# Hybrid encoder layer: sums by whole-array blocks of values and twos, one denominator row per head inverted by way of transfers

## The chip, the cores and the metric

The kernel runs on all 8 cores of one Trainium2 chip, each core on one of the 8 batch entries, with no exchange between them. The metric is device time in microseconds of the slowest core, for one execution.

## The reference

```python
h = rmsnorm(x, pre_norm); parts = h @ w_in          # S 2048, D 1024, 11264 columns
# A: three groups (dilation 1, 4, 16), 8 heads of 64, keys within +-64 in each residue class
out_a = sum_g softmax(lse)_g * attention_g          # = sum_g numerator_g / sum_g denominator_g
# B: 8 heads of 64, 32 x 64 grid, neighbourhood 8 rows x 16 columns, learned bias
out_b = softmax(q k * 64**-0.5 + bias) @ v
# C: 4 heads of 128 into 256 memory tokens
out_c = softmax(q km * 128**-0.5) @ vm
# merge: gates[b] = sigmoid(logits + merge_bias)
y = sum_b gates[b] * ((out_b_ * silu(g_b)) @ w_branch_b)
out = x + rmsnorm(y @ w_out, post_norm)
```

No maximum is subtracted in the kernel. Each branch needs numerators (probabilities times values) and denominators (sums of probabilities), and then numerator / denominator x gate. The kernel sums with twos and not ones, since silu(g) = g (1 + tanh(g/2)) / 2.

## The kernel before, in words

Everything is held with features on partitions and tokens along the free dimension. `Sched` (L28) records each instruction on its engine in the order in which the Python code runs, and adds waits by keys of what is read and written. So each engine works its list strictly in program order, and SyncE (SP) its DMAs. Weights come by GpSimd's DMAs into a ring of ten slots (`WQ`).

The stages on one core are: the normalisation of x with the first projections (to about 105 us), branch A in twelve windows counted from 0 (`run_window`, L801; to about 505 us), a seam, branches B and C in 16 groups (L1081 on; to about 826 us), the merge (L1121 on, to about 1080 us) and the output projection.

A window of A handles a pair of heads (two times 64 rows) of one dilation in 4 or 8 steps. A step takes scores of both heads into two banks (`s_part`, L735), the exponential on ScalarE (L744), the mask on VectorE (L748) and, two steps later, the sums (`pv_part`, L788). Between them stand "dense" chunks: projections for the next window (`mm_group`, L414, eight matmuls of 512 columns) with their rotary parts. `evict` (L768, L771) adds the two sum banks `NB` (bank 0, numerators) and `DB` (bank 1, denominators) to `accn` and `accd` in SBUF. Group order makes a pair of heads complete four times: after windows 4, 5, 10 and 11. Then `fin_chunks` (L496) makes the gate by a projection, and `half` (L524) takes the reciprocal of the denominators on VectorE, 256 columns at a time (L528). These wait in a list `dveq`, from which the steps take one at a time.

A group of B and C is one head pair and one block of 512 tokens of B (five items) and 0, 1 or 2 items of C, 96 items in all. An item takes scores (L1009; C: L1054) into the same two banks, the exponential (L1015; C: L1059), the product with the bias table (L1022, B only), and two items later the sums (L1033; C: L1065 and L1068). The dense chunks are spread over the items. `fin` (L974) closes a block: ScalarE copies `DB` out (L978), VectorE multiplies `NB` with the gate (L980), and two half reciprocals go into `dveq` (L985); GpSimd does the last product (L988). The sums by V and by twos use 64 columns of the array for each head, at rows 0 to 63 and 64 to 127 of a bank:

```python
for (bank, lhs) in ((NB, None), (DB, twos)):
    for k_, (t, u0, n, s0, off) in enumerate(st):
        for h in range(2):
            lt = vB[:, t, (2 * jj + h) * 64:(2 * jj + h + 1) * 64] if lhs is None else lhs[:, 0:64]
            m = pe.matmul(banks[bank][h * 64:(h + 1) * 64, 64 * u0:64 * (u0 + n)], lhsT=lt,
```

The bias table is built in 16 halves by `ebr_half` (L640, L644): one buffer `rp` is loaded by SP, ScalarE takes its exponential in place, GpSimd multiplies it into the table, and only then the next half is loaded.

At the seam A to B, which is straight-line code, the last four gate chunks of A, the eight q and k projections of B's first pair and four bias halves stand one behind the other. At the end of B and C all engines but TensorE pass a barrier.

## Time and profile before

| | us |
|---|---|
| median of 2 runs | 1179.79 |
| lowest and highest run | 1151.01, 1208.58 |
| the profiled execution, time | 1153.93 |
| the profiled execution, span of its slowest core (core 3) | 1152.4 |
| spans of the 8 cores | 1138.9 to 1152.4 |

The profile is of one execution, core 3. Busy time is the time in which at least one instruction of an engine ran. A wait names the instruction whose end released it. "Granted clock" 1.00 is 2.4 GHz of TensorE, and 0.5 is 1.2 GHz; a mean between them is a mixture of the two. Matmuls are pipelined, so their durations overlap: the distance between two starts says what one costs.

### The profile page before, as it was taken

To read this page: it belongs to the slowest core of one execution; us is meant where nothing else is said; L and a number is where in the kernel's file an instruction comes from. 1 tells how busy PE (TensorE), PEld (TensorE's weight loads), DVE (VectorE), ACT (ScalarE), POOL (GpSimd) and SP (SyncE) were. 2 spreads that over 40 slices of the span, in tenths; PEclk is the share of its full clock that TensorE was granted. 3 is DMA by queue.
4 is the path that set the end of the run, shared out by engine and by line. 5 is a ranking of instruction groups with operands and counts; after the bars stand their busy time and mean duration, and the time that the engine had idled before them with its cause. 6 is when DMAs were issued, how large, how long until landed. Compare 5 with 4: busy or idle time off the path is not lost.

```text
span 1152.4 us, 19234 instructions; the slowest of 8 cores (1138.9 to 1152.4 us)
## 1 busy us (share of the span) xinstructions
PE 1009.1 (88%) x6256; PEld 496.4 (43%) x6256; DVE 659.4 (57%) x821; ACT 508.8 (44%) x763; POOL 380.3 (33%) x334
## 2 busy tenths in 40 slices
PE   3479999999889999888889988877799999999993
PEld 2244655554455554543344432322244444444441
DVE  4376457568773778564867776777622222222356
ACT  4365654433346444434655554534232222222564
POOL 0146143335454434555421111111243334333100
PEclk9799999999999999898999998989899999999997
DMA  9789021120231303823210113100440407000287
GB/s 236 169 133 111 5 38 19 19 38 2 31 44 17 40 1 39 115 39 55 43 33 4 19 19 55 19 1 1 55 56 1 56 1 98 14 1 1 86 255 262
DMA packets 66080, 64.27 MB, mean 56 GB/s; under 512 B 2688, under 2 KB 59008, under 8 KB 65920
## 3 DMA queue, kind: packets, MB, share of 16 engines
q0 software_dynamic: 55200, 30.41, 22.1%
q1 hardware_dynamic: 10784, 32.64, 9.2%
q8 instruction: 53, 0.87, 0.3%
q14 instruction: 43, 0.35, 0.1%
HBM read 85.06 MB, written 8.39 MB: 81 GB/s over the span
## 4 chain that ended last, share of the span: by engine, by line
PE 68%; DVE 11%; DMA 8%; issue 6%; ACT 4%; POOL 2%; SPq 0%; DVEq 0%; ACTq 0%; POOLq 0%
PE psall L414 33%; PE psall L335 22%; PE psall L735 3%; PE psall L788 3%; DVE t L985 3%; PE psall L1033 3%; DMA xs<-x 2%; DMA accn<-x 2%; DVE pA L1022 2%; DMA rp<-rpbg 2%; PE psall L488 1%; PE psall L1009 1%; DMA out<-on 1%; DVE tF L528 1%; DMA ring<-w_in 1%
## 5 line engine op out<-in xcount | busy, mean ns | idle before, releaser
L414 PE MATMUL psall<-hT,ring 128*128 128x512 bf16 x1536 | 378.9, 391 | 17.5 <-DMA ring<-w_in 12.7
L414 PEld LDWEIGHTS psall<-hT,ring 128*128 128x128 bf16 x1536 | 143.5, 100 | 201.6 <-issue 62.6
L335 PE MATMUL psall<-hT,ring 128*128 128x512 bf16 x768 | 183.1, 382 | 3.9 <-DVE tF L980 2.7
L1157 DVE TENSOR_TENSOR tt<-psall,sg 128x512 f32<-128x512 f32 x96 | 66.2, 691 | 180.5 <-ACT sg L1146 173.2
L1146 ACT ACTIVATE sg<-psall,mb_sb 128x512 f32<-128x512 f32 x96 | 65.8, 688 | 176.1 <-PE psall L335 176.1
L414 PE MATMUL psall<-ring,hT 128*128 128x256 bf16 x1024 | 133.4, 280 | 7.6 <-ACT vA L436 4.8
L480 DVE TENSOR_TENSOR t<-psall,multi 128x512 f32<-128x512 f32 x96 | 66.0, 687 | 99.4 <-ACT multi L475 73.9
L414 PEld LDWEIGHTS psall<-ring,hT 128*128 128x128 bf16 x1024 | 107.2, 116 | 36.4 <-issue 18.8
L492 POOL TENSOR_TENSOR qT<-t,t 128x512 bf16<-128x512 f32 x48 | 65.0, 1355 | 158.3 <-DVE t L490 131.1
L335 PEld LDWEIGHTS psall<-hT,ring 128*128 128x128 bf16 x768 | 75.4, 98 | 96.2 <-issue 7.0
L985 DVE RECIPROCAL t<-t 128x256 f32<-128x256 f32 x64 | 109.7, 1734 | 1.6 <-ACT t L978 0.5
L744 ACT ACTIVATE pA<-psall 128x896 bf16<-128x896 f32 (+1 forms) x80 | 77.9, 974 | 61.5 <-PE psall L735 47.7
L475 ACT ACTIVATE multi<-psall 128x512 bf16<-128x512 f32 x96 | 57.4, 598 | 95.9 <-PE psall L414 93.6
L1015 ACT ACTIVATE pA<-psall 128x1024 bf16<-128x1024 f32 (+3 forms) x80 | 73.3, 916 | 40.4 <-PE psall L1009 38.1
L492 POOL TENSOR_TENSOR kT<-t,t 128x512 bf16<-128x512 f32 x48 | 66.9, 1398 | 63.0 <-DVE t L490 62.9
L1022 DVE TENSOR_TENSOR pA<-pA,multi 128x1024 bf16<-128x1024 bf16 (+4 forms) x112 | 68.1, 618 | 32.9 <-ACT pA L1015 29.4
L748 DVE TENSOR_TENSOR pA<-pA,multi 128x896 bf16<-128x896 bf16 (+1 forms) x80 | 61.7, 771 | 39.5 <-ACT pA L744 39.5
L1160 POOL TENSOR_TENSOR uu<-tt,tt 128x512 f32<-128x512 f32 x32 | 40.5, 1267 | 114.1 <-DVE tt L1157 114.1
L490 DVE TENSOR_TENSOR t<-psall,multi 128x512 f32<-128x512 f32 x96 | 64.9, 680 | 0.2 <-DVE t L490 0.2
L105 POOL DMA_DIRECT2D ring<-w_in x44 | 40.2, 918 | 61.9 <-DMA accn<-x 29.4
L1033 PE MATMUL psall<-pA,vA 128*64 128x512 bf16 (+4 forms) x224 | 31.4, 323 | 31.7 <-DVE pA L1022 27.8
L528 DVE RECIPROCAL tF<-accd 128x256 f32<-128x256 f32 x32 | 55.9, 1747 | 5.2 <-POOL za L531 4.4
(103 smaller groups left out, 1216.1 us busy)
## 6 DMA issues: line engine op xcount, KB each, us to landing
ring<-w_in POOLq DMA_DIRECT2D x44, 512.0 KB, 8.3
xs<-x SPq DMA_DIRECT2D x16, 512.0 KB, 6.0
out<-on SPq DMA_DIRECT2D x16, 512.0 KB, 3.8
accn<-x SPq DMA_DIRECT2D x8, 512.0 KB, 12.4
accd<-x SPq DMA_DIRECT2D x8, 512.0 KB, 12.2
rp<-rpbg SPq DMA_DIRECT2D x16, 224.0 KB, 2.6
ring<-w_mem POOLq DMA_DIRECT2D x4, 512.0 KB, 7.5
ring<-w_out POOLq DMA_DIRECT2D x4, 512.0 KB, 17.8
```

Source lines behind the costliest of these rows:

```text
L335: m = pe.matmul(banks[bank_i][0:ncols, 0:n_], lhsT=wv[:, c, col0:col0 + ncols], rhs=r, start=(c == 0), stop=(c == nchunk - 1))
L414: m = pe.matmul(banks[bank][:, cols], lhsT=lhs_fn(c), rhs=rhs_fn(c), start=(c == 0), stop=(c == 7))
L480: sch.op("dve", lambda e: e.tensor_tensor(out=t1s[i1][:, :], in0=banks[bx][:, :], in1=ropeC[:, sl], op=ALU.mult), reads=[bkey(bx), ("ropeC ...
L492: sch.op("pool", lambda e: e.tensor_tensor(out=dst[:, sl], in0=t1[:, :], in1=t2[:, :], op=ALU.add), reads=[("t1", i1), ("t2", i2)], writes ...
L528: sch.op("dve", lambda e: e.reciprocal(out=tF[:, o:o + 256], in_=accd[:, jj, s2]), reads=[("accd", jj)], writes=["tF"])
L744: sch.op("act", lambda e: e.activation(out=p[:, :, lo:hi], in_=sv, func=AF.Exp, scale=0.125), reads=[bkey(SB), bkey(SB + 1)], writes=[("p" ...
L985: sch.op("dve", lambda e: e.reciprocal(out=tD[:, o:o + 256], in_=tD[:, o:o + 256]), reads=[kD], writes=[kD])
L1015: sch.op("act", lambda e: e.activation(out=p[:, :, 0:ncol], in_=sv, func=AF.Exp, scale=0.125), reads=[bkey(SB), bkey(SB + 1)], writes=[("p ...
L1022: sch.op("dve", lambda e: e.tensor_tensor(out=pv_, in0=pv_, in1=ev, op=ALU.mult), reads=[("p", ip), ("ebr", 2 * pair), ("ebr", 2 * pair + ...
L1033: m = pe.matmul(banks[bank][h * 64:(h + 1) * 64, 64 * u0:64 * (u0 + n)], lhsT=lt, rhs=p[:, h, off:off + 64 * n], start=(si == 0 and k_ == ...
L1146: sch.op("act", lambda e: e.activation(out=sgs[b][:, :], in_=banks[b][:, :], func=AF.Sigmoid, bias=mb_sb[:, b * 8 + nch:b * 8 + nch + 1]), ...
L1157: sch.op("dve", lambda e: e.tensor_tensor(out=tts[b][:, :], in0=banks[3 + b][:, :], in1=sgs[b][:, :], op=ALU.mult), reads=[bkey(3 + b), (" ...
```

## The change

1. The value tiles `vA` grow from 256 to 384 columns: for each head pair v of head 0, 64 columns of the constant 2, v of head 1. A 128-column slice is then [v0, twos] or [twos, v1], and one whole-array matmul for each head gives numerators and denominators together: head 0 into bank `NB` (numerators in rows 0 to 63, denominators below), head 1 into bank `DB` the other way round. `accn` and `accd` are mixed in the same way. C keeps its own products.
2. Since all 64 denominator rows of a head are equal, one row is enough. `fin_start` (A) and `fin` (B, C) send one row for each head by DMA into a small tile over 64 or 128 partitions, VectorE takes the reciprocal of 4, 8 or 32 columns, and by way of the DRAM scratch `scr` it is read back spread over the partitions. `later(n, fn)` and `tick` put these steps off by so many items (B, C: reciprocal and write one item on, read back two, last product four).
3. `fin` of B copies two rows on ScalarE (1 x 512 each) and multiplies twice on VectorE (64 x 512); C copies one row. `fin_chunks` of A multiplies twice on 64 partitions on VectorE and once on GpSimd.
4. The seam A to B goes: the q and k projections and three more bias halves stand in window 11, the last gate chunks of A in groups 1 and 2 of B. The barrier after B and C goes, and keys take its place.
5. Buffers: gates use one temporary and not two, C's queries two and not four, DMA descriptors half of the reserved space.

```diff
-    nc = bass.Bass("TRN2", target_bir_lowering=False)
+    nc = bass.Bass("TRN2", target_bir_lowering=False, dynamic_dma_scratch_size=8192)
...
-    vA_cms = [sb("vA", [128, 16, 256], BF16) for _ in range(2)]
+    vA_cms = [sb("vA", [128, 16, 384], BF16) for _ in range(2)]
     vAs = [c_.__enter__() for c_ in vA_cms]
+    vvs = [v_[:, :, :].rearrange("p t (j k d) -> p (t j) k d", j=2, d=64) for v_ in vAs]
...
+        sch.op("dve", lambda e: e.memset(vvs[0][:, :, 1, :], 2.0), writes=[("v2", 0)])
...
-        def dve_flush(keep=0):
-            while len(dveq) > keep:
-                dveq.pop(0)()
+        evq = []
+
+        def later(n, fn):
+            evq.append([n, fn])
+
+        def tick():
+            for x_ in evq:
+                x_[0] -= 1
+            due = [x_ for x_ in evq if x_[0] <= 0]
+            for x_ in due:
+                evq.remove(x_)
+            for x_ in due:
+                x_[1]()
...
+                for h in range(2):
+                    r_ = slice(64 * h, 64 * h + 64)
+                    sch.op("dve", lambda e: e.tensor_tensor(out=accn[r_, jj, sl], in0=accn[r_, jj, sl],
+                                                            in1=accd[r_, jj, sl], op=ALU.mult),
...
+        def fin_start(jj):
+            sch.dma("sp", out=rgB[0:64, :], in_=accn[64:65, jj, :].rearrange("o (p f) -> o p f", f=32),
+                    reads=[("accn", jj)], writes=[("rgB", 0)], semkey="gB0")
...
+            later(1, mid)
+            later(2, back)
...
+                        for (s_, t_) in its:
+                            kt, q0, nq, scol, segs = steps[s_][t_]
...
+                            for h in range(2):
+                                v0 = 192 * jj + 64 * h
+                                m = pe.matmul(banks[(NB, DB)[h]][:, bc:bc + n], lhsT=vA[:, kt, v0:v0 + 128],
...
-                for n in range(5):
+                for tb in range(4):
+                    dense += [qkB_chunk(0, 0, tb), qkB_chunk(0, 1, tb)]
+                for n in range(8):
                     dense.insert(4 * n + 3, ebr_half)
...
+            if two:
...
+                sch.inherit(kN + (0,), kN)
+                dcopy(NB, 64)
+                nmul(DB, 64)
+                dcopy(DB, 0)
+                nmul(NB, 0)
...
+            def mid():
+                sch.op("dve", lambda e: e.reciprocal(out=rg, in_=rg), reads=rk, writes=rk)
+                sch.dma("sp", out=scr[i, 0:nd_].rearrange("(p f) -> p f", p=128), in_=rg, reads=rk,
+                        writes=[("scr", i)], semkey="sC%d" % i)
...
+            later(2, mid)
+            later(3, back)
+            later(5, last)
...
+            if gi in (1, 2):
+                for tb in (2 * gi - 2, 2 * gi - 1):
+                    ch = fin_chunks(1, 1, tb, True)
+                    dense.append(lambda c_=ch: (c_[0](), c_[1]()))
...
         drain_pv(0)
-        dve_flush()
-        sch.barrier(pe=False)
+        settle()
```

Three places show what stands where. First TensorE in group 0 of B, from one projection to the next, before (L1033 are the sums, `vA` the values, L1054 scores of C):

```order
L414 MATMUL psall<-hT,ring_8 128x512 x8
L1033 MATMUL psall<-pA,vA 64x384 x2
L1033 MATMUL psall<-pA,vA 64x64 x2
L1033 MATMUL psall<-pA,twos 64x384 x2
L1033 MATMUL psall<-pA,twos 64x64 x2
L1054 MATMUL psall<-memT,kmT 128x512 x2
L414 MATMUL psall<-hT,ring_8 128x512 x8
```

and now (L1114 are the sums, L1135 the scores of C):

```order
L420 MATMUL psall<-hT,ring_8 128x512 x8
L1114 MATMUL psall<-pA,vA 128x384 x2
L1114 MATMUL psall<-pA,vA 128x64 x2
L1135 MATMUL psall<-memT,kmT 128x512 x2
L420 MATMUL psall<-hT,ring_8 128x512 x8
```

The two products by `twos` are gone, and the products by `vA` have 128 columns of weights and not 64. Second, VectorE around the first two endings (`fin`) of group 0, before (L980 is the product with the gate, L985 the half reciprocals, L1022 the bias product, L595 a gate):

```order
L980 TENSOR_TENSOR t_32<-psall,accd 128x512
L985 RECIPROCAL t_31<-t_31 128x256
L1022 TENSOR_TENSOR pA<-pA,multi 128x1024
L595 SCALAR_TENSOR_TENSOR accd<-t_28,psall 128x512
L980 TENSOR_TENSOR tF<-psall,accn 128x512
L985 RECIPROCAL t_31<-t_31 128x256
L985 RECIPROCAL t_30<-t_30 128x256
L1022 TENSOR_TENSOR pA<-pA,multi 128x2x448
L1022 TENSOR_TENSOR pA<-pA,multi 128x2x64
L985 RECIPROCAL t_30<-t_30 128x256
```

and now (L1026 and L1039 are the products with the gate, L1053 the small reciprocals, L1104 the bias product, L630 a gate):

```order
L1026 TENSOR_TENSOR t_31<-psall,accd 64x512 x2
L1104 TENSOR_TENSOR pA<-pA,multi 128x1024
L630 SCALAR_TENSOR_TENSOR accd<-t_28,psall 128x512
L1039 TENSOR_TENSOR t_32<-psall,accn 128x512
L1053 RECIPROCAL rgC<-rgC 128x8
L1104 TENSOR_TENSOR pA<-pA,multi 128x2x448
L1104 TENSOR_TENSOR pA<-pA,multi 128x2x64
L1053 RECIPROCAL rgC<-rgC 128x4
L1104 TENSOR_TENSOR pA<-pA,multi 128x2x384
L1104 TENSOR_TENSOR pA<-pA,multi 128x2x128
```

The four half reciprocals of 256 columns became one of 8 and one of 4, each one item behind its ending, and the first ending has two products on 64 partitions. Third, TensorE at the end of window 11, where the seam begins, before (L788 sums of A, L414 projections; the row of `hT,ring_3` to `ring_9` repeats up to the first scores of B, L1009):

```order
L788 MATMUL psall<-pA,vA 64x256 x2
L788 MATMUL psall<-pA,vA 64x128 x2
L788 MATMUL psall<-pA,twos 64x256 x2
L788 MATMUL psall<-pA,twos 64x128 x2
L788 MATMUL psall<-pA,vA 64x64 x2
L788 MATMUL psall<-pA,twos 64x64 x2
L414 MATMUL psall<-hT,ring_3 128x512 x8
L414 MATMUL psall<-hT,ring_8 128x512 x8
L414 MATMUL psall<-hT,ring_9 128x512 x8
L414 MATMUL psall<-hT,ring_3 128x512 x8
```

and now (L823 sums of A, L420 projections, L1091 scores of B):

```order
L420 MATMUL psall<-hT,ring_9 128x512 x8
L420 MATMUL psall<-hT,ring_8 128x512 x8
L420 MATMUL psall<-hT,ring_9 128x512 x8
L823 MATMUL psall<-pA,vA 128x128 x2
L823 MATMUL psall<-pA,vA 128x256 x6
L823 MATMUL psall<-pA,vA 128x128 x2
L1091 MATMUL psall<-qT,kT 128x512 x2
L420 MATMUL psall<-hT,ring_10 128x512 x8
L823 MATMUL psall<-pA,vA 128x64 x2
L1091 MATMUL psall<-qT,kT 128x512 x2
```

The q and k projections (`ring_8`, `ring_9`) stand inside the window, no gate chunk (`ring_3`) of the last pair stands there, and scores of B begin ahead of A's last sums.

## Rows read from the trace of the kernel before

**Rows 1.** Page, part 1: engine, busy us (share of span), instructions.
```profile
PE 1009.1 (88%) x6256; PEld 496.4 (43%) x6256; DVE 659.4 (57%) x821; ACT 508.8 (44%) x763; POOL 380.3 (33%) x334
```

**Rows 2.** Windows: stretch, length, busy us (count) by engine, granted clock, DMA.
```profile
105.00:460.00 355.00, 334.04 (x2524) 185.88 (x2522) 236.81 (x315) 165.31 (x235) 150.81 (x117) 1.00 0.20 26
...
500.00:545.00 45.00, 37.18 (x185) 15.17 (x184) 26.59 (x28) 16.36 (x27) 24.22 (x27) 0.89 0.34 55
...
545.00:830.00 285.00, 236.85 (x1420) 96.84 (x1417) 203.04 (x230) 148.07 (x206) 62.05 (x59) 0.95 0.18 25
...
830.00:1080.00 250.00, 248.84 (x1150) 112.44 (x1148) 69.37 (x99) 67.11 (x97) 91.89 (x77) 1.00 0.21 26
```

**Rows 3.** Waits of PE, 545 to 830 us: total us, times, longest.
```profile
PE psall L1033 <- DVE pA L1022: 27.8, 19, 3.0
PE psall L1065 <- DVE tF L980: 4.9, 5, 1.2
PE psall L1065 <- DVE t L980: 3.5, 3, 1.5
PE psall L1009 <- ACT pA L1015: 3.2, 3, 1.2
PE psall L335 <- DVE tF L980: 2.7, 1, 2.7
PE psall L1033 <- ACT pA L1015: 2.5, 2, 1.2
...
PE psall L1033 <- DVE t L980: 1.2, 1, 1.2
```

**Rows 4.** Groups by form: busy us, mean ns | idle before, releaser.
```profile
L985 DVE RECIPROCAL t<-t 128x256 f32<-128x256 f32 x64 | 109.7, 1734 | 1.6 <-ACT t L978 0.5
...
L1015 ACT ACTIVATE pA<-psall 128x1024 bf16<-128x1024 f32 x52 | 53.2, 1023 | 15.1 <-PE psall L1009 13.9 <-DVE t L985 1.2
...
L978 ACT ACTIVATE t<-psall 128x512 f32<-128x512 f32 x32 | 19.0, 594 | 16.3 <-POOL accd L988 12.0 <-PE psall L1068 4.3
...
L980 DVE TENSOR_TENSOR t<-psall,accd 128x512 f32<-128x512 f32 x8 | 5.5, 690 | 18.4 <-PE psall L1033 18.4
```

**Rows 5.** Timeline of PE: start us, us, instruction (547 to 554 us).
```profile
547.88 1.90 PE L414 MATMUL psall<-hT,ring 128*128 128x512 bf16 x8
549.62 0.59 PE L1065 MATMUL psall<-pA,vm 128*128 128x512 bf16 x2
550.05 0.59 PE L1068 MATMUL psall<-pA,twos 128*128 128x512 bf16 x2
550.58 0.39 PE L1009 MATMUL psall<-qT,kT 64*128 64x448 bf16 x4
550.90 1.90 PE L414 MATMUL psall<-hT,ring 128*128 128x512 bf16 x8
552.74 0.41 PE L1033 MATMUL psall<-pA,vA 128*64 128x512 bf16 x2
552.98 0.38 PE L1033 MATMUL psall<-pA,twos 128*64 128x512 bf16 x2
553.29 0.39 PE L1009 MATMUL psall<-qT,kT 64*128 64x384 bf16 x4
```

**Rows 6.** DMA issues: count, KB each, median us to landing.
```profile
accn<-x SPq DMA_DIRECT2D x8, 512.0 KB, 12.4
...
rp<-rpbg SPq DMA_DIRECT2D x16, 224.0 KB, 2.6
```

**Rows 7.** Timeline of ACT, POOL and PE: start us, us, idle before.
```profile
484.18 0.58 ACT L640 ACTIVATE rp<-rp 128x448 f32<-128x448 f32 x1 [6.69 <-DMA rp<-rpbg]
...
484.89 2.43 POOL L644 TENSOR_TENSOR multi<-rp,colm 128x448 bf16<-128x448 f32 x3 [3.90 <-ACT rp L640]
...
826.87 3.57 PE L335 MATMUL psall<-hT,ring 128*128 128x512 bf16 x8 [2.73 <-DVE tF L980]
...
838.42 1.89 PE L335 MATMUL psall<-hT,ring 128*128 128x512 bf16 x8 [1.16 <-ACT sg L1146]
```

More of the change, by code:

```diff
@@ L242, in build @@
     out = nc.dram_tensor("out", [S, D], F32, kind="ExternalOutput").ap()
+    scr = nc.dram_tensor("scr", [5, 4096], F32, kind="Internal").ap()
     sch = Sched(nc)
@@ L436, in f @@
                     sch.op("act", lambda e: e.activation(
[L437 to L438 removed]
+                        out=vvs[slot][:, 4 * kp:4 * kp + 4, 0:3:2, :],
+                        in_=banks[b][:, :].rearrange("p (u h d) -> p u h d", u=4, d=64), func=AF.Copy),
                         reads=[bkey(b)], writes=[("vA", slot, kp)])
@@ new lines, in c1 @@
+                sch.op("pool", lambda e: e.tensor_tensor(out=za[:, 2 * hf + jj, sl], in0=accn[:, jj, sl],
+                                                         in1=t1[:, :], op=ALU.mult),
+                       reads=[("nr", jj, tb, 0), ("nr", jj, tb, 1), ("t1", i1)], writes=[("za", 2 * hf + jj, tb)])
+                if tb == 3:
+                    nr = [("nr", jj, t_, h) for t_ in range(4) for h in range(2)]
+                    sch.inherit(("accn", jj), ("accn", jj), ("rB", jj), *nr)
+                    sch.inherit(("accd", jj), ("accd", jj), ("rA", jj), *nr)
@@ L1028, in fpv @@
                         def fpv(pe):
-                            for (bank, lhs) in ((NB, None), (DB, twos)):
-                                for k_, (t, u0, n, s0, off) in enumerate(st):
-                                    for h in range(2):
-                                        lt = vB[:, t, (2 * jj + h) * 64:(2 * jj + h + 1) * 64] if lhs is None else lhs[:, 0:64]
-                                        m = pe.matmul(banks[bank][h * 64:(h + 1) * 64, 64 * u0:64 * (u0 + n)], lhsT=lt,
-                                                      rhs=p[:, h, off:off + 64 * n],
-                                                      start=(si == 0 and k_ == 0), stop=(last and k_ == len(st) - 1),
-                                                      skip_group_check=True)
+                            for k_, (t, u0, n, s0, off) in enumerate(st):
+                                for h in range(2):
+                                    v0 = 192 * jj + 64 * h
+                                    m = pe.matmul(banks[(NB, DB)[h]][:, 64 * u0:64 * (u0 + n)], lhsT=vB[:, t, v0:v0 + 128],
+                                                  rhs=p[:, h, off:off + 64 * n],
+                                                  start=(si == 0 and k_ == 0), stop=(last and k_ == len(st) - 1),
+                                                  skip_group_check=True)
                             return m
-                        sch.op("pe", fpv, reads=sorted({("vA", hf, t // 2) for (t, _, _, _, _) in st}) + [("p", ip), "twos"],
+                        sch.op("pe", fpv, reads=sorted({("vA", hf, t // 2) for (t, _, _, _, _) in st}) + [("p", ip), ("v2", hf)],
                                writes=[bkey(NB), bkey(DB)])
                         if last:
-                            fin(zb[:, pair, 512 * b:512 * b + 512], ("zb", pair, b))
+                            fin(zb[:, pair, 512 * b:512 * b + 512], ("zb", pair, b), True)
                     return mask, pv
@@ L1121, in build, with was @@
     yT = sb("yT", [128, 8, S], BF16).__enter__()
+    def was(*names):
+        return [k for k in sch.state if isinstance(k, tuple) and k[0] in names]
+    for nch in range(8):
+        for tb in range(4):
+            sch.inherit(("yT", nch, tb), *was("vA", "v2", "qT", "qz"))
+    for b in range(3):
+        sch.inherit(("wbr", b), *was("qT", "qz", "kT"))
+        sch.inherit(("sg", b), *was("kT", "ebr", "qT", "qz"))
+        sch.inherit(("tt", b), *was("kT", "ebr"))
+    sch.inherit("uu", *was("kT", "ebr"))
     zs = (za, zb, zc)
```

186 lines of the change are left out of this document (106 added, 80 removed).

## The prediction, made before the change was run

> **What bounds the kernel now.** I read the page's busy shares first, then the windows, then the waits of TensorE in the window that loses most, then single rows. TensorE is busy for 88% of the span [rows 1], so the question is where its other 12% lies and whether the change reaches it. The windows answer [rows 2]: from 830 to 1080 us (the merge) it is idle for 1.2 us at full clock, and nothing there can be won. From 105 to 460 us (branch A) it is idle for 21 of 355 us. From 545 to 830 us (branches B and C) it is idle for 285 - 236.9 = 48 us, and its mean clock is 0.95: some 28 us ran at the lower level, 1.2 instead of 2.4 GHz, after such gaps. From 500 to 545 us (the seam A to B) it is idle for 7.8 us at 0.89. So stage B/C, with its seams, is where a change can pay.
>
> In that stage TensorE waits for VectorE: 27.8 + 4.9 + 3.5 + 2.7 + 1.2 = 40.1 us [rows 3]. The 19 waits of 27.8 us are for the mask product (L1022), itself a short instruction; it is late since VectorE works its list in order and two reciprocals stand ahead. One half reciprocal takes 1.73 us, and there are 64, 109.7 us [rows 4], more than half of VectorE's 203 us in the stage [rows 2].
>
> **The change, part by part.**
>
> *Values and twos in one weight block.* It removes 640 of 6256 matmul instructions (all the `twos` products of A and B). A reader who counts instructions would expect half of that work to go. The timeline says no [rows 5]: the pair of 64-column products by V starts at 552.74 us, the pair by twos 0.24 us later, the scores 0.31 us after that. So two 64-column matmuls of 512 columns run beside each other in the time of one, four take 0.55 us. Two whole-array ones (L1068, 550.05 to 550.58 us) take 0.53 us up to the next scores. Streaming time is equal. What goes is a change of array shape: eight projections take 1.84 us up to the start of a 64-column product and 1.74 us up to a whole-array one [rows 5]. That is 0.10 us for each of 80 steps of A and 80 of B, 16 us together. Ends: 0 (where TensorE waits anyway) and 160 x 0.12 = 19.
>
> *The reciprocals of B and C.* 64 x 1.73 = 110 us leave VectorE. Added are 16 x 2 products on 64 partitions in place of 16 on 128; time goes by the 512 columns, so 16 x 0.69 = 11 us more [rows 4], and 32 reciprocals of 4 or 8 columns. The trace has none of that width; it lies between a thousandth of a half reciprocal's 1.73 us and that itself, and I take 0.2 us, by its column count: 6 us. VectorE falls from 203 to about 110 us of the stage, and the cause of the 40.1 us of waits is gone. Three things come back. First, scores use one pair of banks, so scores, exponential (1.02 us [rows 4]) and next scores follow each other. In 17 of 96 items no projection stands between; there TensorE has only the 0.55 us of products, and waits 1.02 - 0.55, with two hand-overs that I set at 0.1 us each about 0.65 us: 11 us. Today VectorE's waits cover this. Second, both sum banks must be read before the next products: two products of 0.69 us on VectorE, and two copies of 0.59 us on ScalarE for one before [rows 4]. The next product comes one item later, 285 / 96 = 3.0 us on average; I take 5 us over 32 endings. Third, VectorE now waits for a transfer ahead of each small reciprocal; 4 us, see the rivals. Net 40 - 20 = 20 us. Ends: 0 and 36.
>
> *The clock.* 0.05 x 285 = 14 us of the stage are lost to the lower level [rows 2]. The gaps that remain are mostly under 1 us, where the removed ones reach 3.0 us [rows 3]. I take 10 of the 14.
>
> *Branch A's endings.* Three of four lie inside windows of A. Each drops eight half reciprocals (8 x 1.73 = 14 us of VectorE [rows 4]) and adds eight products on 64 partitions (5.5 us by the 0.69 us row). TensorE's waits here are short, 21 us in all [rows 2]. I take 3 us; ends 10 and, if the transfers hold VectorE up, -5.
>
> *The seam A to B.* The eight q and k projections move into window 11, and the last gate projections into groups 1 and 2 of B; TensorE's work is the same, no reciprocals stand in between. Idle time and low clock give at most 7.8 + 0.11 x 45 = 12.8 us [rows 2]. Against it stands the bias table: eight of its 16 halves are now asked for inside window 11, five before, all through one buffer, and ScalarE waits for its landing in program order, once for 6.69 us [rows 7]. Net 5 us, ends 13 and -12.
>
> *The seam B to merge.* Without the barrier ScalarE's sigmoids no longer wait for the last reciprocals. The 1.16 us wait goes, and eight projections at 3.57 us fall back to 1.9 [rows 5, 7]: 3 us. The last endings now run some 10 us into the merge, but their columns (token block 3) are read only after three other blocks.
>
> *Gates on one buffer, q of C on two, half of the descriptor scratch, two memsets:* nothing. The gate's temporary is read by VectorE, now lightly loaded; two queries of C are in flight at most; 50 weight loads are spread over the span.
>
> The sum is 16 + 20 + 10 + 3 + 5 + 3 = 57 us, taken from the profiled execution's 1153.9 us (span 1152.4): 1097 us. That execution lies 2.2% under the median of the two runs shown, 1179.8 us, and near the lower of them, so the forecast is for an execution of its kind.
>
> **Rivals.**
>
> *Scores and exponentials become the bound.* Where VectorE no longer waits, ScalarE does: it gains 16 copies, and all go ahead of the next exponential. For it: TensorE waits for exponentials already, 3.2 + 2.5 us [rows 3]. Against: ScalarE is busy for 148 of 285 us [rows 2]. Then half of the 20 us and all of the 10 us stay away: 1097 + 10 + 10 = 1117, and with the seam giving nothing 1122 us.
>
> *The bias table fills window 11.* At the worst landing a half costs 6.69 + 0.58 + 2.43 = 9.7 us [rows 7]; the seven behind the first take 68 us. TensorE's work there is 24 projections (or their like) at 1.74 us and eight steps at 0.9, 49 us: 19 us more, 1116 us. Against it: the median landing is 2.6 us [rows 6].
>
> *Small transfers come late (slower).* Every ending is now a chain: copy a row, scatter it over 64 or 128 partitions, take the reciprocal, write it to memory, read it back spread. There are 36 chains. The reciprocal stands in VectorE's list ahead of a mask that is needed two items later; that leaves three items, 3 x 3.0 us, less 1.4 for the two copies and less 1.0 that I set for the reciprocal and the mask behind it: 6.6 us from issue to landing. The nearest rows are 2.6 us for the bias loads, and 12.4 us for the first loads in the crowd at the start [rows 6]. At 2.6 us nothing is late. Each microsecond over 6.6 costs up to 36 us; at 8.2 us my whole gain is gone, at 9 us the time is 1097 + 36 x 2.4 = 1183 us. Against it: outside window 11 the DMA engines are busy for 18% in this stage [rows 2]. The Trainium skill (DMA: Bandwidth & Descriptors, the table of quick facts) says that pieces under 512 bytes make the engine read, modify and write. The scattered pieces here are 16, 32 and 128 bytes, and no row before shows such a transfer; the rule is what makes this rival more than a name.
>
> *Half the matmuls is half the time.* If the two 64-column tiles did not overlap, 80 + 80 steps would each save 0.24 us more, 38 us: 1059 us. The start times of [rows 5] speak against it.
>
> **How the numbers follow.** Forecast 0.70; scores and exponentials 0.14; bias table 0.06; late transfers 0.07; halved matmuls 0.03. The forecast's own spread runs from 1067 us (the good ends of all but the seams: 3 + 16 + 4 + 7 us more) to 1125 (waits give 8, the clock 4, the seam A to B -5). Range 1067 to 1132 us: it holds the first two rivals with room for both in part, and leaves out late transfers and halved matmuls. A measurement of this kernel tells about 2% from no change, so faster means under 1131 us: 0.88; within 2%, 0.07; slower, 0.05, nearly all of it late transfers.
>
> **What would show it.** Right: stage B/C some 40 us shorter and its clock near 1.0; waits for the mask near nothing; short waits of scores for exponentials, 10 us or more; whole-array products at 0.53 us for 512 columns, projections ahead of them at 1.74. Wrong: VectorE waiting for the gathered row for more than 2 us each time, TensorE waiting for masks behind it, window 11 much longer than its 49 us of work, or products at half their time.

## The result, and the profile after

The changed kernel takes 1188.1 us (median of 11 runs; the kernel before, timed beside it on the same chip, 1152.4 us). The ratio is 1.032, with a 95% interval from 1.029 to 1.036. The forecast of 1097 us, with a range up to 1132, was wrong in its sign. (Some runs of every kernel are disturbed and reach into medians; the ratios below leave them out and are the numbers to compare.) The profiled execution took 1188.1 us, and its slowest core spans:

```profile
span 1186.8 us, 18471 instructions; the slowest of 8 cores (1156.9 to 1186.8 us)
...
PE 1002.7 (84%) x5616; PEld 503.3 (42%) x5616; DVE 538.6 (45%) x811; ACT 516.2 (43%) x779; POOL 360.0 (30%) x318
```

Beside [rows 1], TensorE lost 640 matmuls as announced and VectorE got much lighter; yet the span grew, and the eight cores now differ by 30 us. Work went away and waiting came. The windows of the same stages on core 3 (columns: window, length, busy time and instructions of each engine, granted clock, share of the DMA engines, GB/s) answer [rows 2]; the later stages are shifted by 30 us:

```profile
105.00:460.00 355.00, 322.91 (x2084) 185.32 (x2083) 211.41 (x300) 158.38 (x226) 134.09 (x103) 0.96 0.23 31
500.00:545.00 45.00, 37.96 (x209) 18.38 (x208) 19.75 (x33) 21.42 (x34) 20.18 (x23) 0.92 0.19 39
545.00:860.00 315.00, 253.33 (x1289) 108.68 (x1288) 124.40 (x231) 163.47 (x232) 67.20 (x66) 0.93 0.40 55
860.00:1110.00 250.00, 236.22 (x1082) 106.31 (x1081) 62.85 (x91) 61.92 (x90) 91.84 (x77) 0.97 0.20 28
```

In B and C TensorE is idle for 315 - 253 = 62 us (48 before) though VectorE is busy for 124 instead of 203 us. The merge, which had no gap before, has 14 us of them. The waits of TensorE in B and C answer [rows 3] (columns: us in total, times, longest):

```profile
PE psall L1114 <- DVE pA L1104: 14.6, 7, 5.7
PE psall L1146 <- DVE t L1026: 9.4, 4, 3.9
PE psall L1146 <- DVE t L1039: 8.3, 3, 3.5
PE psall L1091 <- ACT pA L1097: 7.0, 10, 1.5
PE psall L336 <- DVE rgC L1053: 5.6, 1, 5.6
PE psall L1114 <- DVE t L1026: 4.8, 2, 3.8
PE psall L1114 <- DVE rgC L1053: 4.5, 2, 2.5
```

The mask (L1104) is still late, now 7 times instead of 19, but by up to 5.7 us. Ahead of it in VectorE's list stands the small reciprocal (L1053), which waits for the gathered row. The waits of VectorE and of SP's queue over the whole span say so:

```profile
DVE tt L1252 <- POOL uu L1255: 26.4, 4, 21.6
DVE rgC L1053 <- DMA rgC<-memT: 22.7, 6, 8.2
```

```profile
SPq L50 <- DMA scr<-rgC: 119.3, 27, 10.7
```

SP, which issues every link of every chain in program order, stands for 119 us in front of the landing of `scr<-rgC`, the write of the reciprocals to memory: whatever stands behind in its list, the next row's gather too, goes out late. The end of the last group, in time order (start, us, then the idle time ahead in brackets), for SP, GpSimd, VectorE and TensorE:

```profile
845.61 0.33 SPq L105 DMA_DIRECT2D scr<-rgC  x1
853.28 1.10 SPq L105 DMA_DIRECT2D memT<-scr  x2
854.54 0.94 SPq L105 DMA_DIRECT2D scr<-rgC  x2
866.27 0.32 SPq L105 DMA_DIRECT2D t<-scr  x1
```

```profile
866.52 1.25 POOL L1068 TENSOR_TENSOR accd<-t,memT 128x512 bf16<-128x512 f32 x1 [20.94 <-DMA memT<-scr]
```

```profile
878.07 1.29 DVE L1252 TENSOR_TENSOR tt<-psall,sg 128x512 f32<-128x512 f32 x2 [21.57 <-POOL uu L1255]
```

```profile
863.23 1.89 PE L336 MATMUL psall<-hT,ring 128*128 128x512 bf16 x8
878.90 1.86 PE L336 MATMUL psall<-za,ring 128*128 128x512 bf16 x4 [13.78 <-DVE tt L1252]
880.56 3.62 PE L336 MATMUL psall<-hT,ring 128*128 128x512 bf16 x8
```

The write issued at 845.61 lets the reads behind it go only at 853.28. The landing of those reads is what ends GpSimd's wait of 20.9 us. Two more writes, issued at 854.54, hold the next read back until 866.27, 11.7 us. The merge's own products stand behind GpSimd's waiting ones, and TensorE waits 13.8 us and then runs eight matmuls at the lower clock (3.62 us where 1.89 is the rule).

A's endings have a second form of it. SP, VectorE and TensorE at the first one (window 5):

```profile
265.01 0.52 SPq L105 DMA_DIRECT2D accn<-scr  x1
```

```profile
272.66 1.41 DVE L540 TENSOR_TENSOR accn<-accn,accd 64x512 f32<-64x512 f32 x2 [3.71 <-DMA accn<-scr]
```

```profile
274.94 5.28 PE L420 MATMUL psall<-hT,ring 128*128 128x512 bf16 x12 [5.64 <-DVE t L498]
```

The spread read lands 7.65 us after its issue. VectorE stands in front of the product with it, the rotary products (L498) behind that hold the projections' banks, TensorE waits 5.64 us, and 12 matmuls then take 5.28 us where 12 at full clock take 2.76.

The stages in numbers, in us. For the first scores of each window or group, the merge's first projection, the output's first and the end, the median moment over the eight cores of the profiled execution is taken; a stage is the distance between two such moments. It shows where a difference lies better than any one core. The scatter is not small everywhere: in the changed kernel groups 9 to 15 take from 131 to 158 us on its eight cores, and window 11 with group 0 takes from 77 to 81 us in kernels that leave it alone.

```
                     before changed    e1    e2    e3    e4    e5    e9   e11   e14
A windows 0-4         158.0   154.6 154.1 154.6 154.5 158.4 154.4 154.0 153.5 154.0
A windows 5-7         115.8   133.0 132.3 120.8 121.2 132.7 120.4 120.1 132.9 120.4
A windows 8-10         91.1    88.8  88.8  88.9  88.8  91.0  88.8  88.8  88.8  88.8
window 11, group 0     87.2    76.7  80.4  79.1  79.0  82.7  80.4  77.2  77.3  77.7
groups 1-3             53.6    68.2  65.1  68.4  64.1  68.0  62.7  63.6  62.7  59.8
groups 4-8             78.5    76.6  76.2  76.1  76.1  78.6  77.1  77.1  76.6  76.9
groups 9-11            49.3    55.2  45.4  50.1  42.1  52.3  44.0  45.1  46.3  42.4
groups 12-15           97.2    97.6  77.2  92.2  78.1  95.3  77.8  79.4 108.2  81.2
merge                 252.4   263.6 256.9 263.7 249.0 264.0 257.0 256.4 260.9 252.5
last stage             67.2    71.8  70.6  71.6  67.9  71.1  72.4  71.5  74.6  70.2
```

Changed against before: 6 us gained in A's quiet windows, 17 lost in windows 5 to 7, 10.5 gained at the seam, 14.6 lost in groups 1 to 3 (which took over four gate projections from the seam), 6 lost in groups 9 to 11, 11 at the merge, 5 in the last stage.

### The profile page after: what moved, and what is told of

It reads as the page before. It is cut to its first block, busy times and chain, and to the rows that moved or that the text cites. A ratio compares the mean times of both kernels' runs of the same rounds, so it can differ in the third digit from the quotient of the medians.

```text
span 1186.8 us, 18471 instructions; the slowest of 8 cores (1156.9 to 1186.8 us)
## 1 busy us (share of the span) xinstructions
PE 1002.7 (84%) x5616; PEld 503.3 (42%) x5616; DVE 538.6 (45%) x811; ACT 516.2 (43%) x779; POOL 360.0 (30%) x318
## 4 chain that ended last, share of the span: by engine, by line
PE 58%; DMA 22%; DVE 6%; issue 5%; ACT 4%; POOL 3%; SPq 2%; DVEq 0%; ACTq 0%; POOLq 0%
PE psall L420 27%; PE psall L336 20%; DMA scr<-rgC 7%; PE psall L771 3%; DMA xs<-x 3%; PE psall L823 2%; DMA rgC<-memT 2%; DMA rp<-rpbg 2%; DMA accn<-x 2%; SPq L105 2%; PE psall L1114 1%; PE psall L506 1%; DMA accn<-scr 1%; DVE accn L540 1%; POOL multi L679 1%
## 5 line engine op out<-in xcount | busy, mean ns | idle before, releaser
L420 PE MATMUL psall<-hT,ring 128*128 128x512 bf16 x1536 | 388.9, 398 | 30.0 <-DVE t L498 12.9
L420 PEld LDWEIGHTS psall<-hT,ring 128*128 128x128 bf16 x1536 | 144.8, 101 | 220.7 <-issue 87.2
L336 PE MATMUL psall<-hT,ring 128*128 128x512 bf16 x768 | 185.3, 385 | 5.6 <-DVE rgC L1053 5.6
L420 PE MATMUL psall<-ring,hT 128*128 128x256 bf16 x1024 | 131.5, 277 | 4.6 <-ACT vA L454 4.6
L420 PEld LDWEIGHTS psall<-ring,hT 128*128 128x128 bf16 x1024 | 106.6, 115 | 33.3 <-issue 16.4
L498 DVE TENSOR_TENSOR t<-psall,multi 128x512 f32<-128x512 f32 x96 | 66.2, 690 | 109.6 <-ACT multi L493 98.7
L1104 DVE TENSOR_TENSOR pA<-pA,multi 128x1024 bf16<-128x1024 bf16 (+4 forms) x112 | 62.1, 557 | 65.2 <-ACT pA L1097 61.4
L1114 PE MATMUL psall<-pA,vA 128*128 128x512 bf16 (+4 forms) x224 | 46.0, 312 | 24.1 <-DVE pA L1104 14.6
L771 PE MATMUL psall<-qT,kT 64*128 64x256 bf16 (+2 forms) x384 | 49.3, 356 | 19.4 <-POOL kT L510 12.2
L105 POOL DMA_DIRECT2D ring<-w_in x44 | 40.1, 917 | 53.2 <-DMA accn<-x 30.0
L1292 PE MATMUL psall<-ring,yT 128*128 128x512 bf16 x256 | 55.4, 379 | 0.0
```

The costliest lines, as they stand in the source:

```text
L105: self.eng[e].dma_start(out=out, in_=in_).then_inc(d[0], 16)
L336: m = pe.matmul(banks[bank_i][0:ncols, 0:n_], lhsT=wv[:, c, col0:col0 + ncols], rhs=r, start=(c == 0), stop=(c == nchunk - 1))
L420: m = pe.matmul(banks[bank][:, cols], lhsT=lhs_fn(c), rhs=rhs_fn(c), start=(c == 0), stop=(c == 7))
L498: sch.op("dve", lambda e: e.tensor_tensor(out=t1s[i1][:, :], in0=banks[bx][:, :], in1=ropeC[:, sl], op=ALU.mult), reads=[bkey(bx), ("ropeC ...
L771: m = pe.matmul(banks[SB + h][:, scol:scol + nq], lhsT=kT[h * 64:(h + 1) * 64, k0:k0 + dil * 127 + 1:dil], rhs=qT[h * 64:(h + 1) * 64, qq: ...
L1104: sch.op("dve", lambda e: e.tensor_tensor(out=pv_, in0=pv_, in1=ev, op=ALU.mult), reads=[("p", ip), ("ebr", 2 * pair), ("ebr", 2 * pair + ...
```

## The experiments

Landing times by the size of the pieces, from the DMA records of all eight cores (median, least, most; us from issue), to which several verdicts refer:

```
write of C's reciprocals  128 pieces of 16 bytes (changed)   4.88  2.33 13.61
                           64 pieces of 32 bytes (e1)        2.94  1.79  7.36
                           32 pieces of 64 bytes (e12)       2.97  1.86  7.84
write of B's reciprocals  128 pieces of 32 bytes (changed)   1.49  1.38  8.77
                          256 pieces of 16 bytes (e8)        3.37  1.54  9.67
spread read of A's, 64 x 8 KB, accn <- scr (changed)     6.74  6.30  8.18
transfers that no edit changed:
write of C's, 64 pieces of 32 bytes (e1)         2.94  1.79  7.36
the same (e8)                                    3.65  2.05 10.27
spread read t <- scr (e1)                        3.26  2.72  7.66
the same (changed)                               4.90  2.74 11.21
```

**e1: C's row in 32-byte pieces.**

```diff
-            rg = rgC[:, i, 0:8 if two else 4]
+            rg = rgC[:, i, 0:8] if two else rgC[0:64, i, 0:8]
...
-                sch.dma("sp", out=rg, in_=src.rearrange("o (p f) -> o p f", f=4), reads=fk,
+                sch.dma("sp", out=rg, in_=src.rearrange("o (p f) -> o p f", f=8), reads=fk,
...
-                sch.dma("sp", out=scr[i, 0:nd_].rearrange("(p f) -> p f", p=128), in_=rg, reads=rk,
+                sch.dma("sp", out=scr[i, 0:nd_].rearrange("(p f) -> p f", f=8), in_=rg, reads=rk,
```

> C's one denominator row goes over 64 partitions x 8 numbers (32-byte pieces) and not over 128 x 4 (16-byte pieces); nothing else is changed. In the trace of the changed kernel the write of C's reciprocals to memory lands in 4.9 us (median of all cores, up to 13.6), that of B's, in 32-byte pieces and twice as large, in 1.5 us. Theory T (16-byte pieces land late, and hold up SP's list, the last products and the start of the merge): landing near 1.5 us, the merge some 9 us shorter, groups 9 to 15 of B/C some 8 us: about 1170 us against 1188. Rival (the crowd in the DMA queues or SP's own order decides, not the piece): landing and time stay, 1183 to 1190 us.

Measured: 1152.2 us, ratio 0.999 (0.998 to 1.001). The edit changes the gather and the write of C's row together, in size and in number of pieces, and is worth 36 us, more than expected: the groups give back 34 (9 to 11 and 12 to 15 most), the merge 7. VectorE's longest wait for a gathered row on core 3 in the groups falls from 8.2 to 4.3 us:

```profile
DVE rgC L1053 <- DMA rgC<-tF: 13.3, 6, 4.3
DVE rgC L1053 <- DMA rgC<-t: 7.6, 4, 3.2
DVE rgC L1053 <- DMA rgC<-memT: 6.5, 3, 2.9
```

**e2: A's chain without its transfers.** The gathers, the write and the two spread reads of `fin_start` are gone.

> All transfers of A's four endings are left out (gathers, write, spread read; the products then use values that were not inverted). Theory T (VectorE waits for the spread read of 2 x 512 KB in front of its rotary products, 5 to 8 us from issue to landing): windows 5 to 7 give back the 17 us that they lost (trace, median of the cores), groups 1 to 3 a little: about 1168 us against 1188. Rival (not the transfer but the gate temporaries, held longer by the new order of products, or the denser second half of the window): 1183 to 1188 us, windows 5 and 6 still near 48 and 52 us.

Measured: ratio 1.015 (1.010 to 1.021). Windows 5 to 7 give back 12 of their 17 us. Against before, 5 us stay there with no transfer at all. Most of the rest that this kernel gains lies in groups 9 to 15, where no chain of A stands and the changed kernel scatters; that part is not explained.

**e3: no chain has transfers.**

> All transfers of all endings of A, B and C are left out (the products use values that were not inverted); matmuls, copies, small reciprocals and products stay. Theory T (the transfers alone turned the gain into a loss): 1105 to 1125 us, near the forecast of 1097. Rival (the moved seam, the single gate temporary and the doubled products and copies cost as much as the reciprocals did): 1140 us or more.

Measured: ratio 0.975 (0.971 to 0.979), lowest run 1121.8 us. This is what the change could give if transfers took no time: 28 us and not 57. The miss is 57 us that did not come and 37 that were lost, 94 in all: some 66 of them go with the transfers, and 28 are there without them. TensorE's waits in the groups (545 to 800 us) of this kernel:

```profile
PE psall L1127 <- DVE t L1020: 11.2, 5, 4.0
PE psall L1072 <- ACT pA L1078: 7.5, 10, 1.5
PE psall L1095 <- DVE t L1020: 5.8, 3, 3.8
PE psall L1127 <- DVE rgC L1043: 3.7, 3, 1.3
...
PE psall L1127 <- DVE t L1033: 1.5, 1, 1.5
```

L1127 and L1095 are the next sums, of C and B; L1020 and L1033 are VectorE's products that empty the sum banks at an ending of B and of C. These waits take 11.2 + 5.8 + 1.5 = 18.5 us, the scores behind the exponentials 7.5.

Two of them are longer than the others, 4.0 and 3.8 us, at the first sums of groups 2 and 3, and all eight cores of this kernel show both. Groups 1 and 2 are where the change put the last gate chunks of A. ScalarE, VectorE and TensorE around the first (L536 and L538 make the gate, L543 are A's products, L546 is GpSimd's, L1020 empties the banks):

```profile
562.00 0.60 ACT L536 ACTIVATE t<-psall 128x512 f32<-128x512 f32 x1 [4.66 <-POOL za L546]
```

```profile
562.70 0.69 DVE L538 SCALAR_TENSOR_TENSOR t<-t,psall 128x512 f32<-128x512 f32 x1 [2.20 <-ACT t L536]
563.31 1.40 DVE L543 TENSOR_TENSOR accn<-accn,accd 64x512 f32<-64x512 f32 x2
564.73 1.41 DVE L1020 TENSOR_TENSOR t<-psall,accd 64x512 f32<-64x512 f32 x2
```

```profile
566.39 1.01 PE L1127 MATMUL psall<-pA,vm 128*128 128x512 bf16 x2 [4.03 <-DVE t L1020]
```

The gate waits for its only buffer, VectorE waits for the gate, and the reading of the banks stands behind both. So up to 7.9 of the 18.5 us belong to the moved gate chunks, and not to the two products that read the banks (1.41 us).

**e4: four 64-column products in place of two whole-array ones**, into the same rows of the same banks, all else as changed.

> Only the whole-array product is undone: the same sums go to the same rows of the same banks, as four 64-column matmuls for two of 128 columns, in pairs beside each other. Theory T (the block saves the change of array shape, 0.10 us in each of 160 steps): 12 to 19 us slower than the changed kernel, about 1203 us. Rival 1 (half the matmuls is half the time): 50 us slower. Rival 2 (TensorE waits anyway): within 3 us of 1188 us.

Measured: ratio 1.036 (1.031 to 1.041) against the changed kernel's 1.032; the intervals overlap. The stages show the effect: 6.0 us in the 60 steps of windows 0 to 4 and 8 to 10, that is 0.10 us a step, and 2.0 us in the 25 steps of groups 4 to 8. Groups 9 to 15 take 5.2 us less than in the changed kernel, and window 11 with group 0 6.0 us more; both are near the scatter of these stages and not read as the block's. By the whole times and these stages the block is worth some 5 to 9 us in all.

**e5: e1, and A's endings with the gate first.** VectorE multiplies both accumulators by the gate with no transfer needed, and GpSimd's product with the spread reciprocals comes a step later.

In short form:

```diff
-  dve:  accn[r_] = accn[r_] * accd[r_]      (waits for the spread read)
-  pool: za = accn * t1                      (holds the gate's temporary)
+  dve:  accn or accd [r_] = itself * t1[r_]
+  later(1): pool: za = accn * accd          (waits for the spread read)
```

> The 32-byte pieces as in the run before, and one edit more, at A's endings: VectorE multiplies numerators and denominators' slots by the gate first, in two products of 64 partitions that need no transfer, and GpSimd's product of the two, which needs the spread reciprocals, is put one step later. Theory W (the endings cost because VectorE stands at its product in front of the transfer, with the gate's only buffer held behind it): windows 5 to 7 of A, 47.4 + 53.5 + 31.3 us, lose 10 to 14 us, the head of the halves after it some more, so about 1140 us. Rival V (what costs is that the transfer is late at all; the wait only goes from VectorE to GpSimd, whose next additions feed TensorE): windows 5 to 7 within 3 us of those, about 1152 us.

Measured: 1137.3 us, ratio 0.986 (0.983 to 0.989). Theory W holds: windows 5 to 7 fall from 132.3 to 120.4 us, as much as with no transfers at all. The same late landing, waited for by another engine, costs nothing.

**e6: e1, and the last chains not emptied ahead of the merge.** `settle()` goes, and a `tick()` stands between the branches of the first blocks.

> The 32-byte pieces, and the last chains of C are not emptied ahead of the output's blocks: their later steps come between the branches of the first blocks. Theory M (the last pair's transfers are waited for by all engines ahead of the merge): the stage from the last window's end shrinks from 257 to about 250 us, 1145 us in all. Rival N (the first block needs these products soon anyway, and with 32-byte pieces nothing is left to hide): 255 to 257 us, 1152 us in all.

Measured: 1146.1 us, ratio 0.994 (0.992 to 0.996); the merge takes 252.5 us for 256.9. Theory M.

**e7: e5 and e6, and the gate's solo chunks over four groups.**

> Both of these edits on the 32-byte pieces, and the gate's eight solo chunks of the last half spread over four groups in place of two. If the three causes are apart (the endings of A 10 to 14 us, the merge's start 5 to 7, the gate's chunks 3 to 5), 1125 to 1133 us, below both kernels. If they share one wait, 1140 to 1145 us.

Measured: 1138.0 us, ratio 0.987 (0.984 to 0.990), no better than e5 alone. Groups 1 to 3 fall from 62.7 to 55.1 us, near the 53.6 of before, and the two long waits at the start of groups 2 and 3 are gone (1.6 us at most for the banks there). Groups 4 to 8 rise from 77.1 to 89.0, of which two projections of 1.8 us are work: spreading the chunks cost more than it gave.

**e8: e1, and B's row in 16-byte pieces.** B's output takes other tokens' denominators there.

```diff
+                    out=scr[i, 0:1024].rearrange("(g p f) -> p g f", g=2, f=4)
```

> C's row goes in 32-byte pieces, and B's in 16-byte pieces in place of 32, as many bytes in twice the pieces; the values of a piece then stand in another order, so that B's output takes other tokens' denominators. Theory T (16-byte pieces land late wherever they stand): B's landing goes from a median of 1.5 to about 5 us, windows of B and C lose 10 us or more against the 32-byte run, 1165 to 1185 us. Rival R (the late landing belongs to C's place in the program, not to the size of the pieces): B's landing stays under 2.5 us and the time at 1152 us.

Measured: 1166.3 us, ratio 1.010 (1.007 to 1.013), 1.1% over e1. B's landing goes from 1.5 to 3.4 us, short of the 5 expected, and groups 1 to 11 and the merge pay for it. Theory T, not R: the late landing goes with the small pieces and not with C's place. Transfers that the edit leaves alone land later too: C's write in 3.65 us for 2.94. The number of pieces doubled with it, so size and number are not told apart here.

**e12: the changed kernel with C's row in 64-byte pieces.**

> The changed kernel with one edit: C's row goes over 32 partitions in 64-byte pieces, a quarter as many as 16-byte ones. If the landing falls with the size of a piece, it is at 1.5 to 2.5 us and the time 1150 us as with 32 bytes (2.9 us landing there); if it rises again since fewer engines share the pieces, over 3 us. Either way nothing under 1145 us, since with 32 bytes the chain is already inside its slack.

Measured: 1154.6 us, ratio 1.001 (0.999 to 1.003); the landing is 2.97 us, as with 32 bytes. So the landing does not keep falling with size.

**e11: the changed kernel with more items between the links**, three, five and seven. One of the 32 products (C's last head, second token block) takes another block's reciprocals, since the last ending uses its buffers again one item too early; the work and the waits are those of the others.

```diff
-            later(2, mid)
-            later(3, back)
-            later(5, last)
+            later(3, mid)
+            later(5, back)
+            later(7, last)
```

> The changed kernel with its 16-byte pieces and one edit: the reciprocal of B and C comes three items behind an ending in place of two, the reading back five in place of three, the product seven in place of five. Theory L (a transfer costs only where it lands behind the item at which an engine stands for it; the landing itself costs nothing): the windows of B and C give back most of the 20 to 25 us that the 32-byte pieces gave, the merge's start does not: 1162 to 1170 us. Rival K (16-byte pieces hold up the queues and the memory for all others): less than 5 us comes back, 1183 to 1188 us.

Measured: ratio 1.028 (1.022 to 1.034), so by its total rival K. The stages say otherwise up to group 11: groups 1 to 11 take 185.6 us for 200.0, as much back as in e1 (186.7), with the 16-byte pieces still in place. In groups 12 to 15 the gain turns round (108.2 for 97.6 us). Three endings in seven items share three buffers there, and VectorE's product now waits for the buffer's last user (540 to 820 us, core 3):

```profile
DVE t L1026 <- POOL accd L1068: 13.3, 2, 7.2
```

Both theories hold in part. The 16-byte pieces still go with late landings of the others, as K says (spread reads `t<-scr` 7.3 us for 4.9 in the changed kernel, median), and up to group 11 this costs nothing, as L says: slack hides a late landing, where a buffer allows the slack.

**e9: e5 and e6 together.**

> The 32-byte pieces, A's endings with the gate first, and the last chains between the merge's first blocks, without the spreading of the gate's solo chunks, which cost 5 us in groups 4 to 7. If the two gains add (16 us and 6 us below 1152), 1132 us, the fastest of all; if they share a wait, 1137 us as with the gate first alone.

Measured: ratio 0.983 (0.979 to 0.987), lowest run 1129.7 us. By their intervals e9 and e5 (0.983 to 0.989) are not surely apart.

**e10: e9, and at B's endings the bank `NB` emptied first**, then `DB`, with C's products as two operations, by the values into `NB` and by twos into `DB`.

> The kernel of the run before, with one edit: at B's endings the numerators' bank is read first, and C's products are written as two operations, so that those by the values wait for one bank and those by twos for the other. Theory P (C's products stand some 15 us in all behind the reading of both sum banks, 1.4 us each time, which the forecast set at 5): 5 to 9 us less in windows of B and C, about 1125 us. Rival Q (VectorE comes late to the first product anyway, held by what stands ahead of it): no change, within 2 us.

Measured: 1133.3 us, ratio 0.984 (0.981 to 0.987). Rival Q: no gain. That TensorE waits there for the emptying of the banks is measured; how to shorten it is not found.

**e13: e9 with a second buffer for the gate's temporary** (in bf16).

> The kernel with 32-byte pieces, the gate first and the last chains inside the merge (1131 us), with one edit: a second buffer for the gate's temporary (in bf16), used in turn by the solo chunks and the gates of B and C. Theory G (in groups 1 and 2 ScalarE waits for the gate's only buffer, and TensorE for ScalarE): groups 1 to 3, 19.4 + 24.4 + 19.8 us, fall by 4 to 8 us, about 1125 us. Rival H (these groups carry 7 us of projections more, and the rest is the two banks of the sums): under 2 us change.

Measured: 1128.6 us, ratio 0.984 (0.978 to 0.989); groups 1 to 3 take 61.9 for 63.6 us. Rival H: the single buffer costs 2 us at most in these groups, and the whole times of e13 and e9 are not apart. The waits at the start of groups 2 and 3 stay with two buffers (2.1 to 2.7 and 3.3 to 3.6 us on the eight cores), since VectorE's gate products still stand ahead of the reading. In the changed kernel these groups are 14.6 us longer than before: four projections of 1.8 us moved there from the seam, which is shorter for it, and the two waits take 3.9 + 3.8 us.

**e14: e9 with one item more between the links** (3, 4, 6).

> The same kernel of 1131 us with one edit: reciprocal, reading back and product of B and C come three, four and six items behind an ending in place of two, three and five. Theory S (VectorE's waits for gathered rows still delay masks): groups 1 to 15 lose 3 to 6 us, about 1127 us. Rival U (with 32-byte pieces the waits are idle time that costs nothing; what TensorE waits for is the reading of the sums' banks): within 2 us, and groups 12 to 15, where three endings share three buffers, rather longer.

Measured: 1126.4 us, ratio 0.980 (0.977 to 0.983), the fastest of the kernels that compute the result. By its interval it is faster than the kernel before and than the changed one; whether by 2% against before, the interval leaves open. Groups 1 to 11 lose 6.7 us against e9, groups 12 to 15 gain 1.8: theory S for the first, rival U's remark for the second. By their intervals e14 and e9 overlap, so the step of some 4 us between them rests on the stages. TensorE's waits in its groups (530 to 800 us):

```profile
PE psall L1151 <- DVE t L1031: 10.2, 5, 3.0
PE psall L1096 <- ACT pA L1102: 8.2, 13, 1.1
PE psall L1151 <- DVE t L1044: 6.0, 4, 2.3
PE psall L1119 <- DVE t L1031: 5.5, 3, 3.8
```

The mask and the small reciprocal are gone from the list; what is left is the emptying of the sum banks (L1031, L1044), of which the two waits behind the moved gate chunks take 3.0 + 3.8 us, and the exponentials (L1102).

## Why the prediction was wrong

*Small transfers.* This is the step that failed: "VectorE now waits for a transfer ahead of each small reciprocal; 4 us". All transfers together cost some 66 us (ratio 1.032 against 0.975 in e3). The sign that the forecast named for it is there: VectorE waits for the gathered row by 3.8 us each time (22.7 us in 6). The forecast had the right rival (0.07, 1183 us) and gave it too little, since it took one number, 2.6 us of a bias load [rows 6], for all links. In e1 the gathers land in a median of 1.8 to 2.3 us, inside the forecast. In the changed kernel the write of 16-byte pieces took 4.9 us, up to 13.6, the other transfers landed later beside it, and SP's list passed the delay on to every link behind it. The rival's slack of 6.6 us was reckoned for one transfer, where the list holds several chains. e1 puts a price on it: 36 us, and e8 shows it from the other side.

That the rival's 1183 us lies near the 1188 measured is luck in part. It supposed every landing at 9 us in 36 chains; in B and C the medians are 1.5 to 4.9 us, and the loss lies in A's endings and the merge as well, which the rival did not price.

The Trainium skill (DMA: Bandwidth & Descriptors, Specifications) says that for transfers under 512 bytes the engine does a read-modify-write. All pieces here lie under that line, and no trace here shows the reading and modifying itself. The measured step lies elsewhere: 16 against 32 bytes was worth 36 us, 32 against 64 nothing (e1, e12).

*A's endings.* Forecast +3 gained, end -5; measured 17 lost in windows 5 to 7, which hold two of the four endings. The place was named (the eight products) but priced by work, 5.5 us an ending. They stood ahead of the rotary products in VectorE's list and waited for a read that landed after 7 us. e5 gives 12 of the 17 back without making any transfer faster. The other 5 stay in e2, e3 and e5 alike. They are not added work of VectorE, which is busy for 81 us of these windows before and for 66 in e3 (core 0). TensorE's waits show where they lie, before (251 to 370 us) and in e3 (248 to 372 us):

```profile
PE psall L735 <- POOL kT L492: 2.4, 3, 0.9
```

```profile
PE psall L765 <- POOL kT L513: 10.8, 3, 5.1
```

The first scores of the next window wait for its last keys, which GpSimd writes. The change lets A's gate chunks begin only in the second half of the window, and the last one stands ahead of those keys on VectorE and GpSimd. That this order makes the keys late is read from the lists; no run moved the chunks back.

*Seam B to merge.* Forecast +3, measured -11. That "the last endings run some 10 us into the merge" without harm was the mistake: GpSimd's own merge products stand behind them in its list. e1 gives back 7, and e6 another 4, though e9, with e6's edit on e5, shows 256.4 us for 257.0.

*Reading both sum banks.* Forecast 5 us over 32 endings; TensorE waits 18.5 us for it without any transfers (e3), 9.4 + 8.3 + 4.8 = 22.5 in the changed kernel, 10.2 + 6.0 + 5.5 = 21.7 in e14. Two of these waits, 7 to 8 us in each kernel, stand behind the moved gate chunks. What is left is 10.6 us in e3 and 15 in e14, so this term was mis-sized by a factor of two to three. The forecast also counted such waits of before, 4.9 + 3.5 + 2.7 + 1.2 = 12.3 us for L980 [rows 3], among the 40.1 that would go; they came back.

*Scores behind exponentials.* Forecast 11 us, measured 7.0 in the changed kernel and 8.2 in e14: there, and a quarter to a third smaller. The small reciprocals, forecast at 0.2 us, take 0.19 (least, median and most in ns):

```profile
L1053 DVE RECIPROCAL rgC<-rgC x32: 126/185/204, 556.0 to 852.1; 128x8 f32<-128x8 f32 x16, 128x4 f32<-128x4 f32 x16
```

*The block product.* Forecast 16 us from 0.10 us a step; measured 0.10 us a step where TensorE is hardly waiting, and 5 to 9 us in all (e4). The price of a step was right, and the number of places where it counts was wrong. That half of the pairs' instructions does not mean half the time held.

*The clock.* Forecast +10. With the gaps came the lower clock: 0.93 in B and C after the change, 0.95 before. It did not come back without transfers either: from 545 to 800 us the clock is 0.96 before, 0.97 in e3 and 0.96 in e14.

*Seam A to B.* Forecast 5. Window 11 and groups 0 to 3 together take 140.8 us before, 144.9 in the changed kernel, 140.8 in e9 and 137.5 in e14: from 4 lost to 3 gained. The rival of the bias table held in part. Window 11 takes 62 to 65 us on the eight cores where the forecast counted 49 us of work. ScalarE's waits for the bias halves, before (458 to 528 us) and changed (470 to 534 us):

```profile
ACT rp L640 <- DMA rp<-rpbg: 18.6, 6, 6.7
```

```profile
ACT rp L675 <- DMA rp<-rpbg: 28.8, 7, 6.0
```

No run tried how much of the window these waits cost.

*Gates of A in groups 1 and 2, gates on one buffer.* Forecast nothing; the two waits behind them take some 8 us in the changed kernel, of which the single buffer makes at most 2 (e13).

*The last stage* is 3 to 5 us longer in nearly every version, but for e3 (67.9 us for 67.2). The forecast had no term for it. TensorE's part of the stage is 55.4 us in all three of before, changed and e3; what differs comes behind its last matmul (median of the cores 12.4 us before, 16.6 changed, 13.2 in e3). Why it differs stays open.

So of the 57 us forecast, the repaired kernels get 20 (e9, 1.7%) to 24 (e14, 2.05%), and e3 28. What VectorE was relieved of counts only down to the next waits: for the sum banks, for the gate chunks that took the seam's place, for the exponentials and for A's last keys.

## What to carry to other kernels

When a computation is replaced by a chain of transfers, reckon each link's landing apart, and for each ask what stands behind the waiting instruction on its engine and behind the transfer in the queue that issues it; the same late landing cost 12 us in front of one engine's list and nothing in front of another's. In this kernel rows in pieces of 32 bytes served as well as 64 and far better than 16: try the piece's size, and look for the slack that the buffers allow before adding items between the links. An engine that is relieved of 110 us gives back only what the next wait leaves: measure that with a kernel in which the replacement costs nothing (e3), before tuning it.

## What was not expected of the hardware

Writes of 128 pieces of 16 bytes to memory landed in 4.9 us (median) and up to 13.6, while 128 pieces of 32 bytes, twice the bytes, landed in 1.5; 64 pieces of 32 bytes took 2.9 and 32 of 64 bytes 3.0, longer than twice as many of 32 bytes. The write in 1.5 us is always B's and the slower ones are C's, so number and place are not told apart. With 16-byte writes about, transfers that nothing was changed on landed later too (3.65 us for 2.94, 4.90 for 3.26). What makes the 16-byte pieces late, no run here tells.
